# Attention on 8 cores: exponentials kept in the score's PSUM bank, the softmax scale folded into the mean square, two low parts moved

**Profile.** The page is one execution under the profiler, slowest core; times in us unless marked ns, Lnnn a source line. Parts: engine busy times, 40 slices in busy tenths (PEclk is TensorE's granted clock), DMA queues, the critical chain, the costliest instruction groups (busy, mean ns, idle before and its releaser), DMA issues.

```text
span 1706.2 us, 17000 instructions; the slowest of 8 cores (1695.5 to 1706.2 us)
## 1 busy us (share of the span) xinstructions
PE 1507.8 (88%) x6708; PEld 1128.7 (66%) x6708; DVE 815.5 (48%) x1145; ACT 428.9 (25%) x751; POOL 1041.9 (61%) x543
## 2 busy tenths in 40 slices
PE   6989899999999999979999999999999998623555
PEld 5767777888888887756778888888767765300001
DVE  1089533566056613877046631664243531565553
ACT  3224532222012202257042210221132521201000
POOL 5767326788788875760558887888726410356662
PEclk9999999999999999999999999999999999856556
DMA  5322102233333332210235333333233369689996
GB/s 160 99 74 75 50 15 86 87 96 92 97 99 99 99 99 72 77 50 1 64 100 159 98 99 99 99 94 95 84 100 113 98 221 332 210 288 325 319 323 224
DMA packets 60287, 216.29 MB, mean 127 GB/s; under 512 B 7120, under 2 KB 8016, under 8 KB 59952
## 3 DMA queue, kind: packets, MB, share of 16 engines
q1 hardware_dynamic: 38880, 141.58, 27.5%
q0 software_dynamic: 18432, 67.12, 12.2%
q10 hardware_dynamic: 2896, 6.52, 1.3%
HBM read 214.79 MB, written 0.26 MB: 126 GB/s over the span
## 4 chain that ended last, share of the span: by engine, by line
PE 71%; DVE 11%; DMA 7%; ACT 4%; issue 3%; POOL 2%; another core or an unknown queue 1%; POOLq 0%; DVEq 0%; ACTq 0%
PE bank L384 34%; PE bank L425 24%; PE bank L1035 2%; DMA XN<-in_peer_u,ro_experts 2%; PE bank L1357 2%; DMA w_hi_spent<-in_peer_v,ro_experts 1%; DMA hT_lo_spent<-in_peer_u,ro_experts 1%; DVE gla_b L870 1%; DMA expert_rows_a<-in_peer_v,ro_experts 1%; DVE gla_la L874 1%; DVE hT_lo L493 1%; DVE gla_la L868 1%; DVE XN L528 1%; PE bank L1027 1%
## 5 line engine op out<-in xcount | busy, mean ns | idle before, releaser
L2162 POOL TENSOR_TENSOR w_hi<-w_raw,zero 128x1024 fp32r<-128x1024 f32 x202 | 389.3, 1927 | 450.5 <-PE bank L425 271.2
L2164 POOL TENSOR_TENSOR w_lo<-w_raw,w_hi 128x1024 fp32r<-128x1024 f32 x202 | 506.7, 2508 | 15.9
L384 PE MATMUL bank<-hT_hi,w_hi 128*128 128x512 f32 x848 | 331.7, 391 | 2.3 <-DVE hT_lo L493 2.3
L384 PE MATMUL bank<-hT_lo,w_hi 128*128 128x512 f32 x848 | 330.5, 390 | 0.0
L384 PE MATMUL bank<-hT_hi,w_lo 128*128 128x512 f32 x848 | 330.4, 390 | 0.0
L384 PEld LDWEIGHTS bank<-hT_hi,w_hi 128*128 128x128 f32 x848 | 159.5, 188 | 37.8 <-issue 4.0
L384 PEld LDWEIGHTS bank<-hT_hi,w_lo 128*128 128x128 f32 x848 | 159.6, 188 | 33.3
L384 PEld LDWEIGHTS bank<-hT_lo,w_hi 128*128 128x128 f32 x848 | 159.6, 188 | 33.1 <-issue 0.2
L425 PE MATMUL bank<-w_hi,hT_hi 128*128 128x512 f32 x416 | 166.3, 400 | 10.2 <-ACT gla_v L782 5.8
L425 PE MATMUL bank<-w_lo,hT_hi 128*128 128x512 f32 x416 | 164.7, 396 | 0.0
L425 PE MATMUL bank<-w_hi,hT_lo 128*128 128x512 f32 x416 | 163.9, 394 | 0.0
(11 more groups left out here) (427 smaller groups left out, 2030.0 us busy)
## 6 DMA issues: line engine op xcount, KB each, us to landing
w_raw<-in_weights SPq DMA_DIRECT2D x202, 512.0 KB, 3.5
tail_ring<-in_tail_weights SPq DMA_DIRECT2D x27, 512.0 KB, 8.9
hT_hi_spent<-in_tail_weights SPq DMA_DIRECT2D x10, 512.0 KB, 12.1
hT_lo_spent<-in_tail_weights SPq DMA_DIRECT2D x10, 512.0 KB, 12.5
w_raw<-in_tail_weights SPq DMA_DIRECT2D x9, 512.0 KB, 9.6
w_hi_spent<-in_tail_weights SPq DMA_DIRECT2D x7, 512.0 KB, 12.4
w_lo_spent<-in_tail_weights SPq DMA_DIRECT2D x5, 512.0 KB, 12.3
X<-in_x ACTq DMA_DIRECT2D x4, 512.0 KB, 10.4
```

The costliest lines, as they stand in the source:

```text
L384: mm = nc.tensor.matmul(bank[:, 0:n], w[:, s, k * P:(k + 1) * P], h[:, k, 0:n], start=(k == 0 and i == 0), stop=(k == KD - 1 and i == 2))
L2162: nc.gpsimd.tensor_tensor(w_hi[:, s, :], w_raw[:, s, :], zeros, ALU.add).then_inc(w_hi_done, 1)
L2164: nc.gpsimd.tensor_tensor(w_lo[:, s, :], w_raw[:, s, :], w_hi[:, s, :].bitcast(F32), ALU.subtract).then_inc(w_split, 1)
```

**Starting point.**

| | before |
|---|---|
| time, median of 3 runs (lowest, highest) | 1712.26 us (1708.9, 1752.33) |
| the profiled execution: its own time, span of its slowest core | 1708.07 us, 1706.2 us |
| busy share of that span: PE, DVE, ACT, POOL | 88%, 48%, 25%, 61% |
| chain that ended last: PE, DVE, DMA, ACT | 71%, 11%, 7%, 4% |

**Computes.**

```python
def attn_mixer(h, w_qkv, q_norm, k_norm, w_out, cos, sin):
    q, k, v = split(h @ w_qkv)                    # 8 query heads, 2 key/value heads, 128 wide
    q = apply_rope(rmsnorm(q, q_norm), cos, sin)  # x * rsqrt(mean(x*x) + 1e-6) * gain, per head
    k = apply_rope(rmsnorm(k, k_norm), cos, sin)
    scale = ATTN_HEAD_DIM ** -0.5
    def block(q_blk):                             # 128 queries against all 512 keys
        s = einsum('bkgqd,bksd->bkgqs', q_blk, k) * scale
        p = softmax(s, axis=-1)
        return einsum('bkgqs,bksd->bkgqd', p, v)
    return concat(block(...)) @ w_out
```

**Change tried.** The exponential is written over the score in its PSUM bank, and VectorE's normalisation reads the bank and writes the SBUF buffer of the probabilities. TensorE therefore waits for the normalisation, not the exponential, before it writes a score bank again, and the wait for a free slot of probabilities moves from ScalarE to VectorE. The softmax scale goes into the query heads' mean square (divided by its square), so that the reciprocal gives the scaled row factor; the two instructions that made scaled copies of the factors are gone, and the sign comes in with a second multiplication in the instruction that follows the row maximum. The low parts of the heads 2 and 3 are computed in the second and third step of VectorE's loop, no longer ahead of it.

```diff
--- before.py
+++ after.py
@@ -217,7 +217,7 @@
         qkv, qn, qr, kT_hi, kT_lo, at_tmp, at_pb, at_pT, at_rstd, at_gain = overlay(
             ("at_qkv", [P, TT, 1536]), ("at_qn", [P, TT, 1280]), ("at_qr", [P, TT, 1280]), ("at_kT_hi", [P, AT_KV, S], F32R),
             ("at_kT_lo", [P, AT_KV, S], F32R), ("at_tmp", [P, 1024]),
-            ("at_probs", [P, 4, S]), ("at_probs_T", [P, 2, TT, S]), ("at_rstd", [P, 112]), ("at_gain_turn", [P, 4, TT * 64]))
+            ("at_probs", [P, 4, S]), ("at_probs_T", [P, 2, TT, S]), ("at_rstd", [P, 48]), ("at_gain_turn", [P, 4, TT * 64]))
 
         sb("normed_place", [P, TT, D])
 
@@ -1016,7 +1016,7 @@
                 between(i)
                 if i < jobs:
                     if i >= SC:
-                        pe.wait_ge(sc_exp, i - SC + 1)
+                        pe.wait_ge(sc_norm, i - SC + 1)
                     score(i // TT, i % TT, PS[SC_BANKS[i % SC]]).then_inc(sc_bank, 1)
                 j = i - LAG
                 if 0 <= j < jobs:
@@ -1037,7 +1037,7 @@
                         mm.then_inc(pv_bank, 1)
             pe.wait_ge(oT_lo, H)
 
-        def act_attend(a, at, H, KT, scale_of, pbuf, pTbuf, between):
+        def act_attend(a, at, H, KT, scale_of, pTbuf, between):
 
             jobs = H * TT
             n = KT * P
@@ -1053,16 +1053,15 @@
                                          PS[2 + j % 2][:, 0:n].rearrange("p (k x) -> p k x", x=P), ACT.Copy).then_inc(pt_sbuf, 1)
                 if i < jobs:
                     a.wait_ge(sc_max, i + 1)
-                    if i >= SC:
-                        a.wait_ge(pt_bank, i - SC + 1)
-                    nc.scalar.activation(pbuf[:, i % SC, 0:n], PS[SC_BANKS[i % SC]][:, 0:n], ACT.Exp, bias=stat[:, 96 + i:97 + i],
+                    e = PS[SC_BANKS[i % SC]][:, 0:n]
+                    nc.scalar.activation(e, e, ACT.Exp, bias=stat[:, 96 + i:97 + i],
                                          scale=scale_of(i), accum_out=stat[:, 128 + i:129 + i]).then_inc(sc_exp, 1)
                 h, kk = divmod(i - LAG - TT, KT)
                 if 0 <= h < H and kk == KT - 1:
                     a.wait_ge(pv_bank, h + 1)
                     nc.scalar.activation(hT_hi[:, h, :], PS[4 + h % 2][:, :], ACT.Copy).then_inc(oT_hi, 1)
 
-        def dve_attend(v, ch, at, H, KT, minus_scale_of, pbuf, between):
+        def dve_attend(v, ch, at, H, KT, scale_of, pbuf, between):
 
             jobs = H * TT
             n = KT * P
@@ -1071,12 +1070,14 @@
                 if i < jobs:
                     v.wait_ge(sc_bank, i + 1)
                     ch.link(nc.vector.reduce_max(stat[:, 64 + i:65 + i], PS[SC_BANKS[i % SC]][:, 0:n], AX_X))
-                    nc.vector.tensor_scalar(stat[:, 96 + i:97 + i], stat[:, 64 + i:65 + i], minus_scale_of(i), None, ALU.mult).then_inc(sc_max, 1)
+                    nc.vector.tensor_scalar(stat[:, 96 + i:97 + i], stat[:, 64 + i:65 + i], scale_of(i), -1.0, ALU.mult, ALU.mult).then_inc(sc_max, 1)
                 j = i - 1
                 if 0 <= j < jobs:
                     v.wait_ge(sc_exp, j + 1)
                     ch.link(nc.vector.reciprocal(stat[:, 160 + j:161 + j], stat[:, 128 + j:129 + j]))
-                    nc.vector.tensor_scalar(pbuf[:, j % SC, 0:n], pbuf[:, j % SC, 0:n], stat[:, 160 + j:161 + j], None,
+                    if j >= SC:
+                        v.wait_ge(pt_bank, j - SC + 1)
+                    nc.vector.tensor_scalar(pbuf[:, j % SC, 0:n], PS[SC_BANKS[j % SC]][:, 0:n], stat[:, 160 + j:161 + j], None,
                                             ALU.mult).then_inc(sc_norm, 1)
                 h, kk = divmod(i - 1 - LAG - TT, KT)
                 if 0 <= h < H and kk == KT - 1:
@@ -1136,8 +1137,8 @@
             link(eng.tensor_tensor(tmp, x2, turn(3), ALU.mult))
             return eng.tensor_tensor(o2, o2, tmp, ALU.add)
 
-        def at_row_scale(first):
-            return lambda i: at_rstd[:, first + 16 * (i // 16) + 4 * (i % TT) + (i // TT) % 4:][:, 0:1]
+        def at_row_scale(i):
+            return at_rstd[:, 16 * (i // 16) + 4 * (i % TT) + (i // TT) % 4:][:, 0:1]
 
         def at_high(j):
             return hT_hi[:, j, :] if j < AT_H else kT_hi[:, j - AT_H, :]
@@ -1227,7 +1228,7 @@
                     e = LATE_AT[i]
                     turned([LATE + e], lambda i: late_bank(e))
 
-            act_attend(a, at, AT_H, TT, at_row_scale(48), at_pb, at_pT, late_heads)
+            act_attend(a, at, AT_H, TT, at_row_scale, at_pT, late_heads)
             ffn_load(a, 1)
             act_added(a, at, KD, 2)
 
@@ -1246,9 +1247,9 @@
                 sums = stat[:, 16 + s0:16 + s0 + w].rearrange("p (t h) -> p t h", t=TT)
                 return nc.vector.tensor_reduce(sums[:, tiles, :], heads(qn)[:, tiles, :, :], AX_X, ALU.add)
 
-            def mean_squares(s0, w):
-                nc.vector.tensor_scalar(stat[:, 64 + s0:64 + s0 + w], stat[:, 16 + s0:16 + s0 + w], 1.0 / P, EPS, ALU.mult,
-                                        ALU.add).then_inc(at_ms, 1)
+            def mean_squares(s0, w, scale=1.0):
+                nc.vector.tensor_scalar(stat[:, 64 + s0:64 + s0 + w], stat[:, 16 + s0:16 + s0 + w], 1.0 / P / scale ** 2, EPS / scale ** 2,
+                                        ALU.mult, ALU.add).then_inc(at_ms, 1)
 
             def low(js, first, bank):
                 for i, j in enumerate(js):
@@ -1273,20 +1274,19 @@
                 v.wait_ge(n_free, copied + 2 * TT + t + 1)
                 sums = head_sums(1, slice(t, t + 1))
             ch.link(sums)
-            mean_squares(0, 32)
+            mean_squares(0, 32, AT_SCALE)
             low(range(2), AT_KV, lambda i: i)
             v.wait_ge(at_sd, 2)
             ch.link(nc.vector.reciprocal(at_rstd[:, 0:32], stat[:, 64:96]))
-            nc.vector.tensor_scalar(at_rstd[:, 48:80], at_rstd[:, 0:32], AT_SCALE, None, ALU.mult)
-            ch.link(nc.vector.tensor_scalar(at_rstd[:, 80:112], at_rstd[:, 0:32], -AT_SCALE, None, ALU.mult))
-            low(range(2, LATE), AT_KV + 2, lambda i: 2 + i)
 
             def late_heads(i):
+                if 2 <= i + 1 < LATE:
+                    low([i + 1], AT_KV + i + 1, lambda _: i + 1)
                 if i - 1 in LATE_AT:
                     e = LATE_AT[i - 1]
                     low([LATE + e], AT_KV + LATE + e, lambda i: late_bank(e))
 
-            dve_attend(v, ch, at, AT_H, TT, at_row_scale(80), at_pb, late_heads)
+            dve_attend(v, ch, at, AT_H, TT, at_row_scale, at_pb, late_heads)
             dve_add(v, at, KD, 2)
```

**Predicted.** The prediction took VectorE to bound the attention's first jobs and TensorE its steady part. An earlier first exponential (3.0 us) and normalisation from the bank (3.0) take 6 us from 1710.5, giving 1704.5 us, range 1700 to 1710.

**Effect.** Run time went down by 0.55%.

With the change the kernel took 1699.2 us (median of 6 runs, 1697.86 to 1700.72), against 1710.62 us before (6 runs, 1704.78 to 1752.33). The ratio is 0.9945, 95% interval 0.9929 to 0.9961, so 6.7 to 12.1 us less, 9.4 in the middle. Ratios and their intervals in this document leave out executions in a slower state of the chip, such as that of 1752.33 us. The prediction was 1704.5 us, 1700 to 1710.

The account below looks back on a forecast made before the run.

Parts of the forecast that it names:

- the first jobs are bound by VectorE, and the later ones by TensorE at 1.99 us each: Attention: VectorE paces the first jobs, where the change acts; in the steady part TensorE starts a job every 1.99 us.
- the first exponential comes 4.3 us earlier and that this nets 3.0 us: Attention's start: without scalings and low parts ahead, ScalarE starts about 4.3 us earlier; 1.3 us come back, netting 3.0.
- moving two low parts gains 1.3 us and gives it back: VectorE's first steps: low parts put behind the first maximum; their 1.3 us return in the next two steps.
- the normalisation from the bank wins 3.0 us: Early attention jobs: reading the bank at 0.685 us, undisturbed by GpSimd, wins back 3.0 of 3.9 us.
- The two waits that changed hands: Attention loop: the new waits hold nobody, since TensorE has waited for the same normalisation one step before.
- The loss that was feared: All 32 attention jobs: VectorE passes 1.99 us per job, losing 0.3 us each, 10 us against 6 won; 1714 us.
- nothing behind the attention gives it back: Stages after the attention: the 6 us gain stays whole, since weights are ahead there.
- The sum: Attention's end: 3.0 + 3.0 = 6 us earlier; from a base of 1710.5 us that gives 1704.5 us.

**Why the direction was right, the size too low, and the two gains not independent.**

The kernel was forecast at 1704.5 us, 6 us less than before, and took 1699.2; the ratio to before is 0.9945 (0.9929 to 0.9961), some 9.4 us less. It ended 0.8 us below the range of 1700 to 1710.

**The main cause.** VectorE's scaling of the row factors and its normalisations, which read and wrote only SBUF, waited for GpSimd, which made a rotary turn and then split weights in SBUF at the same time. The normalisation took 0.49 us alone, but 1.1 to 1.8 us in the first jobs, ending 0.3 us after GpSimd's instruction; read from the bank, it took 0.75 us in all 32 jobs. With the exponential in the bank and nothing else changed, the attention went from 76.2 to 72.8 us on most cores, of 71.8 with the whole change. With nothing of the change made but GpSimd's turn left out, it took 71.8 us as well. This agrees with the Trainium skill, "SBUF — State Buffer", section "Who interferes with whom": VectorE shares a pair of SBUF ports with GpSimd; an instruction of VectorE in a two-port mode contends for it, and one with at most one SBUF input outside those modes does not. The traces bear out the second half: the row maximum (0.68 us), the low parts (0.68) and the normalisation from the bank (0.75) never grew beside GpSimd. That the normalisation in SBUF ran in a two-port mode is not seen in a trace; its waits, and its 0.49 us against 0.75 from the bank, fit it.

**That the first jobs are bound by VectorE, and the later ones by TensorE at 1.99 us each: right.** The pace is 1.99 us after the change too, and the longer normalisation is hidden under it.

**That the first exponential comes 4.3 us earlier and that this nets 3.0 us: right for the kind of core it was read on, missed for most others, and not a gain by itself.** The 4.33 us of ScalarE's idle time were read on one of three cores on which a single scaling had waited 2.4 us for GpSimd; on the other five the same idle time was 2.1 us. The first exponential came 4.2 us earlier on cores of the first kind and 1.9 on the others. Once the exponential stays in the bank, folding the scale in gained 3.2 us on the first kind and 1.0 on the others. Folded in alone, it gained 1.8 us on the first kind and nothing on the others: there the first exponential came 1.0 us earlier, but the first normalisation then waited 2.57 us for GpSimd, and the attention took the same 76.2 us. Nor is the late first exponential a cost in itself: without GpSimd's turn it came 4.1 us after the first score and the attention was still at 71.8 us. The step that missed is to take the idle time of one core as time on the path of all, whatever VectorE does next.

**That moving two low parts gains 1.3 us and gives it back: right in the sum.** With the exponential in the bank the attention took 71.8 us with the move and without it. Without the bank the move gained 1.9 us on three cores and nothing on a fourth, by where the first normalisation fell beside GpSimd.

**That the normalisation from the bank wins 3.0 us: right in mechanism, a little low on most cores.** The bank alone gained 3.4 us, or 3.0 on cores with the long scaling. The duration was taken as 0.685 us, the row maximum's; it was 0.751. The two waits that changed hands weren't seen to hold anybody: the attention is as short with them as without GpSimd's turn and with the old waits. The loss that was feared, VectorE passing 1.99 us a job, did not come: where it set the pace, a job took 1.70 us.

**That nothing behind the attention gives it back: right as far as it can be seen.** At full clock the projection and the second FFN took 434.5 to 434.6 us in every trace that had full clock there. In the profiled run a granted clock of 0.81 for 15 us took 2.2 us of the gain.

**The sum.** The attention became 4.4 us shorter on the cores with the short scaling and 5.5 to 6.2 on the others. The forecast of 6 us fits the latter, and by like terms (3.0 and 3.2 us measured); that the slowest core was of that kind was luck, since five of eight were not. Before, three of eight cores had the long scaling in each of two traces, so a gain near 6 us is, as an estimate, what the slowest core is likely to see. That lies below the interval's 6.7 to 12.1 us. The rest, 0.5 to 6 us, isn't explained. In the profiled pair it lies in the expert layer (229.4 to 222.8 us), a stage that also differed by several us between two traces of the unchanged kernel (220.3 to 229.4, and 216.6 to 224.9). The change without the move, whose attention is just as short, measured 3.4 to 10.6 us less. The time is that of the slowest of eight cores, and late stages help to decide which that is; the middle of the eight is steadier. It was 1697.7 us in the profiled run before and 1691.2 after, 6.5 less, and 1701.7 us before (median of 13 runs) and 1695.2 (of 10) with the change without the move, 6.4 less. So some 6.5 us, not 9.4, is what a typical core gained, still 2 more than the 4.4 of most attentions. Chance in the late stages would account for the rest, but that wasn't shown.

**What to carry to other kernels.**

A time in which one engine idles is worth only what the next engine makes of it. Before you shorten VectorE's work ahead of a loop, look at the minimum and the maximum of its instructions' durations: one that takes 0.49 us at the median and 1.8 at most is waiting for something, and time saved ahead of it can turn into a longer wait (here 1.63 us became 2.57). Where GpSimd works in SBUF beside VectorE, a form that takes its input from PSUM can win although it is slower alone (0.75 for 0.49 us here). And read several cores: three of eight had 2.4 us where five had 0.17, and the page shows only the slowest.

**What was not expected of the hardware.**

- Which engine is held is decided within some tens of ns or less. The scaling took 0.17 us on core 0 (739.15, GpSimd's record from 739.14) and 2.40 us on core 3 (740.66, GpSimd's from 740.67), in the same kernel and the same run, and the first case left the attention 1.8 us shorter. The start of the record doesn't tell who is held: on core 3 it was VectorE, whose record starts first. On the 24 cores of the three traces with this scaling (two of the kernel before, one with the bank alone) VectorE's record starts between 10 ns ahead of GpSimd's and 14 ns behind it, and VectorE was held on 8 of them, with both outcomes at 9 ns ahead. The instructions of GpSimd's turn themselves stayed at 2.34 to 2.44 us each.
- A half granted clock (1.2 for 2.4 GHz) early in the attention cost nothing in one place and 0.7 us in another. After the change core 0 had full clock from 740 to 753 us and core 4 a mean of 0.87, and both took 71.8 us to the projection; TensorE was waiting there anyway.

```profile
740.00:753.00 13.00, 9.53 (x47) 6.35 (x47) 12.50 (x31) 9.26 (x22) 12.69 (x6) 1.00 0.00 1
```

```profile
740.00:753.00 13.00, 10.39 (x48) 7.89 (x48) 12.50 (x31) 9.39 (x22) 12.69 (x6) 0.87 0.01 1
```

  On core 2 it fell on the first scores, which VectorE and ScalarE were waiting for: the first exponential came 2.7 us after the first score, for 2.0, and the attention took 72.5 us, for 71.8. Before its first score TensorE had been idle for 2.00 us there, as on core 0, which kept full clock. The two cores' rows, 2 first and then 0, from the first score on (PEclk is the third number from the end):

```profile
738.90:742.30 3.40, 3.40 (x8) 2.72 (x9) 2.42 (x6) 2.54 (x5) 3.40 (x2) 0.51 0.00 0
```

```profile
737.70:741.10 3.40, 2.36 (x9) 1.61 (x9) 3.06 (x8) 2.80 (x5) 3.40 (x2) 1.00 0.00 0
```

- ScalarE's exponential took 0.75 us with its output in PSUM, for 0.78 with it in SBUF.
